# Prefix sums on TensorE, the first expert's list in two halves, and its turns in two PSUM banks

### What does this kernel compute?

```python
def expert_choice_moe(h, w_router, w1, w3, w2):
    B, L, D = h.shape
    cap = EC_CAPACITY * L // N_EXPERTS            # 2 * 2048 // 16 = 256
    aff = jax.nn.softmax((h @ w_router).astype(jnp.float32), axis=-1)
    gates, idx = lax.top_k(jnp.swapaxes(aff, 1, 2), cap)
    xin = jax.vmap(lambda hb, ib: hb[ib])(h, idx)
    hid = jax.nn.silu(jnp.einsum('becd,edf->becf', xin, w1)) * jnp.einsum('becd,edf->becf', xin, w3)
    y = jnp.einsum('becf,efd->becd', hid, w2) * gates[..., None].astype(h.dtype)
    return jax.vmap(lambda yb, ib: jnp.zeros((L, D), yb.dtype).at[ib.reshape(-1)].add(yb.reshape(-1, D)))(y, idx)
```

### What does the change do?

TensorE now adds up the tiles too: 15 more products, each with the masks shifted by one more tile, accumulate into the bank of the places, and 16 narrow products give each expert's total of the first mask alone. VectorE's doubling steps go. The first expert's one-hot is made in three operations (all tiles of the first 128 places, half the tiles of the second 128, the other half), its list is made and read in two halves, and each half's gather is issued by itself. The first expert's four turns alternate between two PSUM banks. The waits of the later experts are only renumbered; their work is as before. The size of one scratch tile changes and two go.

```diff
@@ -789,12 +787,14 @@
             pool.indirect_dma_start(out=b.gathered[:, h], out_offset=None, in_=d.h2,
                                     in_offset=bass.IndirectOffsetOnAxis(ap=b.idx_next[:, h:h + 1], axis=0)).then_inc(s.gathered[h], 16)
 
-    pool.wait_ge(s.idx_ready, 1)
-    gather()
+    for h in range(2):
+        pool.wait_ge(s.idx_ready, h + 1)
+        pool.indirect_dma_start(out=b.gathered[:, h], out_offset=None, in_=d.h2,
+                                in_offset=bass.IndirectOffsetOnAxis(ap=b.idx_next[:, h:h + 1], axis=0)).then_inc(s.gathered[h], 16)
     free = FREE3 + 24 * NCH
     with pool.Fori(0, E - LATE) as i:
 
-        pool_wait(pool, s, s.idx_ready, i + 2)
+        pool_wait(pool, s, s.idx_ready, i + 3)
         pool_wait(pool, s, s.turned_full, i * 4 + 4)
         gather()
         for h in range(2):
@@ -805,7 +805,7 @@
                                     in_=b.y_t[:, h], in_offset=None, compute_op=ALU.add).then_inc(s.scattered, 16)
 
     def gather_next(e):
-        pool_wait(pool, s, s.idx_ready, e + 2)
+        pool_wait(pool, s, s.idx_ready, e + 3)
         pool_wait(pool, s, s.turned_full, e * 4 + 4)
         gather()
 
@@ -1057,19 +1057,29 @@
     pe.transpose(b.turned[:, 0:P], b.thr_wide, b.ident).then_inc(s.count_full, 1)
     pe.wait_ge(s.masks_ready, 2)
     masks = b.masks.rearrange("p m e t -> p (m e t)")
-    pe.matmul(b.aux[0], b.lower_b, masks, start=True, stop=True).then_inc(s.places_full, 1)
-    pe.matmul(b.aux[1], b.ones_b, masks, start=True, stop=True).then_inc(s.totals_full, 1)
+    for t in range(TILES):
+        mm = pe.matmul(b.aux[1][:, 0:E], b.ones_b, b.masks[:, 0, :, t], start=t == 0, stop=t == TILES - 1)
+    mm.then_inc(s.totals_full, 1)
+    places = b.aux[0].rearrange("p (e t) -> p e t", t=TILES)
+    pe.matmul(b.aux[0], b.lower_b, masks, start=True, stop=False)
+    every = b.masks.rearrange("p m e t -> p (m e) t")
+    for step in range(1, TILES):
+        mm = pe.matmul(places[:, :, step:], b.ones_b, every[:, :, 0:TILES - step], start=False, stop=step == TILES - 1)
+    mm.then_inc(s.places_full, 1)
 
 
 def tensor_experts(pe, b, s, main, blocks, take_block, product, next_main):
 
+    def list_half(e, h):
+        for tile in range(TILES):
+            mm = pe.matmul(b.score[:, h * 8:h * 8 + 5], b.onehot[:, tile, h * P:(h + 1) * P],
+                           b.values[:, bass.ds(e, 1), tile, :].rearrange("p o v -> p (o v)"), start=tile == 0, stop=tile == TILES - 1)
+        return mm
+
     def make_list(e):
-        pe.wait_ge(s.onehot_ready, e + 1)
-        for h in range(2):
-            for tile in range(TILES):
-                mm = pe.matmul(b.score[:, h * 8:h * 8 + 5], b.onehot[:, tile, h * P:(h + 1) * P],
-                               b.values[:, bass.ds(e, 1), tile, :].rearrange("p o v -> p (o v)"), start=tile == 0, stop=tile == TILES - 1)
-        mm.then_inc(s.list_full, 1)
+        pe.wait_ge(s.onehot_ready, e + 2)
+        list_half(e, 0)
+        list_half(e, 1).then_inc(s.list_full, 1)
 
     def turn(q, e):
 
@@ -1081,10 +1091,19 @@
             mm = pe.transpose(b.turned[:, k * P:(k + 1) * P], b.gathered[:, h, (4 * half + k) * P:(4 * half + k + 1) * P], b.ident)
         mm.then_inc(s.turned_full, 1)
 
-    pe.wait_ge(s.place_ready, 1)
-    make_list(0)
+    pe.wait_ge(s.place_ready, 2)
+    pe.wait_ge(s.onehot_ready, 1)
+    list_half(0, 0).then_inc(s.list_full, 1)
+    pe.wait_ge(s.onehot_ready, 2)
+    list_half(0, 1).then_inc(s.list_full, 1)
     for q in range(4):
-        turn(q, 0)
+        if q % 2 == 0:
+            pe.wait_ge(s.gathered[q // 2], 16)
+        if q >= 2:
+            pe.wait_ge(s.xin_ready, q - 1)
+        for k in range(4):
+            mm = pe.transpose([b.turned, b.aux[0]][q % 2][:, k * P:(k + 1) * P], b.gathered[:, q // 2, (4 * (q % 2) + k) * P:(4 * (q % 2) + k + 1) * P], b.ident)
+        mm.then_inc(s.turned_full, 1)
     def expert(e, more):
         pe.wait_ge(s.xin_ready, e * 4 + 4)
         for j in range(8):
@@ -1402,13 +1421,13 @@
     main = Count()
     main.n = FREE3 + 24 * NCH
 
-    def input_hi(q, e):
+    def input_hi(q, e, bank=b.turned):
         act.wait_ge(s.turned_full, e * 4 + (q + 1))
         act.activation(b.xin_hi[:, 4 * (q % 2):4 * (q % 2) + 4, q // 2 * P:(q // 2 + 1) * P],
-                       b.turned.rearrange("p (k c) -> p k c", k=4), ACT.Copy).then_inc(s.xin_hi_done, 1)
+                       bank.rearrange("p (k c) -> p k c", k=4), ACT.Copy).then_inc(s.xin_hi_done, 1)
 
     for q in range(4):
-        input_hi(q, 0)
+        input_hi(q, 0, [b.turned, b.aux[0]][q % 2])
     def root(a, e, k):
         act.wait_ge(s.f_ms, k + 1)
         act.activation(b.f_root[:, a:e], b.f_ms[:, a:e], ACT.Sqrt).then_inc(s.f_sqrt, 1)
@@ -1846,27 +1865,20 @@
     for v in range(2):
         done(dve.tensor_copy(value(v), b.ids[:, :, v].unsqueeze(1).to_broadcast([P, E, TILES])))
 
+    seq = float(SEQ)
+    above = b.aux[0].rearrange("p (e t) -> p e t", t=TILES)
     dve.wait_ge(s.totals_full, 1)
-    done(dve.tensor_copy(b.total, b.aux[1].rearrange("p (e t) -> p e t", t=TILES)))
-    src, bufs = b.total, [b.sum_a, b.sum_b]
-    for n, step in enumerate((1, 2, 4, 8)):
-        o = bufs[n % 2]
-        done(dve.tensor_copy(o[:, :, 0:step], src[:, :, 0:step]))
-        done(dve.tensor_tensor(o[:, :, step:], src[:, :, step:], src[:, :, 0:TILES - step], ALU.add))
-        src = o
-    done(dve.tensor_tensor(b.sum_a, b.sum_b, b.total, ALU.subtract))
+    done(dve.tensor_scalar(b.total, b.aux[1][:, 0:E], seq, None, ALU.subtract))
     dve.wait_ge(s.places_full, 1)
-    done(dve.tensor_tensor(b.above, b.aux[0].rearrange("p (e t) -> p e t", t=TILES), b.sum_a, ALU.add))
-
-    done(dve.tensor_tensor(b.above[:, E:], b.above[:, E:], b.sum_b[:, 0:E, TILES - 1:TILES].to_broadcast([P, E, TILES]), ALU.add))
-    for m in range(2):
-        half = b.above[:, m * E:(m + 1) * E]
-        done(dve.scalar_tensor_tensor(out=half, in0=half, scalar=float(SEQ), in1=b.masks[:, m], op0=ALU.subtract, op1=ALU.mult))
-    done(dve.scalar_tensor_tensor(out=b.place[:, 0:E], in0=b.above[:, 0:E], scalar=float(SEQ), in1=b.above[:, E:], op0=ALU.add, op1=ALU.add))
+    done(dve.tensor_tensor(b.above[:, E:], above[:, E:], b.total.unsqueeze(2).to_broadcast([P, E, TILES]), ALU.add))
+    dve.scalar_tensor_tensor(out=b.above[:, 0:E], in0=above[:, 0:E], scalar=seq, in1=b.masks[:, 0], op0=ALU.subtract, op1=ALU.mult).then_inc(s.place_ready, 1)
+    done(dve.tensor_tensor(b.above[:, E:], b.above[:, E:], b.masks[:, 1], ALU.mult))
+    dve.wait_ge(s.place_ready, 1)
+    done(dve.scalar_tensor_tensor(out=b.place[:, 0:E], in0=b.above[:, 0:E], scalar=seq, in1=b.above[:, E:], op0=ALU.add, op1=ALU.add))
 
     done(dve.tensor_copy(b.place[:, E], b.place[:, 0]))
     dve.tensor_copy(b.values[:, E], b.values[:, 0]).then_inc(s.place_ready, 1)
-    dve.wait_ge(s.place_ready, 1)
+    dve.wait_ge(s.place_ready, 2)
 
 
 def vector_experts(dve, b, s, split_lo, los, done, link):
@@ -1881,7 +1893,7 @@
 
     def read_list(e):
 
-        dve.wait_ge(s.list_full, e + 1)
+        dve.wait_ge(s.list_full, e + 2)
         r = b.score[:, 0:16].rearrange("p (h v) -> p h v", h=2)
         done(dve.tensor_copy(b.list_next.rearrange("p (h v) -> p h v", h=2), r[:, :, 0:4:3]))
         n = b.list_next.rearrange("p (h v) -> p h v", h=2)
@@ -1890,19 +1902,38 @@
         done(dve.tensor_tensor(b.gate_next, b.gate_sum, r[:, :, 4], ALU.add))
         dve.tensor_copy(b.idx_next, b.idx_f).then_inc(s.idx_ready, 1)
 
-    def input_lo(q, e):
+    def input_lo(q, e, bank=b.turned):
         dve.wait_ge(s.xin_hi_done, e * 4 + (q + 1))
         at = (slice(None), slice(4 * (q % 2), 4 * (q % 2) + 4), slice(q // 2 * P, (q // 2 + 1) * P))
-        dve.tensor_tensor(b.xin_lo[at], b.turned.rearrange("p (k c) -> p k c", k=4), b.xin_hi[at].bitcast(F32), ALU.subtract).then_inc(s.xin_ready, 1)
+        dve.tensor_tensor(b.xin_lo[at], bank.rearrange("p (k c) -> p k c", k=4), b.xin_hi[at].bitcast(F32), ALU.subtract).then_inc(s.xin_ready, 1)
 
     def hidden_lo(j, i):
         dve.wait_ge(s.hid_hi_done, i * 8 + (j + 1))
         dve.tensor_tensor(b.hid_lo[:, j, :], b.hid[:, j % 2, :], b.hid_hi[:, j, :].bitcast(F32), ALU.subtract).then_inc(s.hid_ready, 1)
 
-    one_hot(0)
-    read_list(0)
+    def hot(tiles, cols):
+        return dve.tensor_tensor(b.onehot[:, tiles, cols], b.iota[:, cols].unsqueeze(1).to_broadcast([P, tiles.stop - tiles.start, P]),
+                                 b.place[:, 0, tiles].unsqueeze(2).to_broadcast([P, tiles.stop - tiles.start, P]), ALU.is_equal)
+
+    lists = b.score[:, 0:16].rearrange("p (h v) -> p h v", h=2)
+    chosen = b.list_next.rearrange("p (h v) -> p h v", h=2)
+
+    def read_rows(h):
+        done(dve.tensor_copy(chosen[:, h], lists[:, h, 0:4:3]))
+        done(dve.scalar_tensor_tensor(out=b.idx_f[:, h:h + 1], in0=chosen[:, h, 0:1], scalar=float(P), in1=lists[:, h, 1:2], op0=ALU.mult, op1=ALU.add))
```

(17 more changed lines are left out.)

### What does the profiler show before the change?

The page is one execution under the profiler, slowest core; times in us unless marked ns, Lnnn a source line. Parts: engine busy times, 40 slices in busy tenths (PEclk is TensorE's granted clock), DMA queues, the critical chain, the costliest instruction groups (busy, mean ns, idle before and its releaser), DMA issues.

```text
span 3506.1 us, 47738 instructions
## 1 busy us (share of the span) xinstructions
PE 3141.8 (90%) x16829; PEld 2529.0 (72%) x16830; DVE 1850.2 (53%) x2593; ACT 1367.7 (39%) x1962; POOL 282.9 (8%) x400
## 2 busy tenths in 40 slices
PE   5789999999398799999999997639999999999996
PEld 2377777777122588788787885239999999999996
DVE  6445756565133334335334334466666666666774
ACT  3533333333254323323223223314445444544653
POOL 1100000000100100100101001000001000100021
PEclk9899999999699899999999998769999999999998
DMA  4842323334677523524424324516666666667885
GB/s 158 319 155 99 123 93 129 103 119 125 236 214 223 210 96 116 179 96 133 163 90 159 137 96 150 196 48 202 214 201 207 211 212 199 203 214 248 291 294 180
DMA packets 163662, 599.56 MB, mean 171 GB/s; under 512 B 19006, under 2 KB 19646, under 8 KB 158702
## 3 DMA queue, kind: packets, MB, share of 16 engines
q1 hardware_dynamic: 115968, 406.29, 34.7%
q0 software_dynamic: 47568, 191.59, 16.7%
HBM read 495.04 MB, written 104.86 MB: 171 GB/s over the span
## 4 chain that ended last, share of the span: by engine, by line
PE 74%; DMA 8%; DVE 8%; issue 6%; ACT 3%; POOLq 1%; POOL 1%; ACTq 0%; DVEq 0%; SPq 0%
PE psum L892 22%; PE psum L894 22%; PE psum L893 22%; PE psum L1228 2%; PE psum L1234 2%; DMA decay<-in_decay_dram 1%; DMA a_u_scratch<-au_stage 1%; PE psum L1081 1%; ACT w_hi L1263 1%; DMA acc_scratch<-y_t,idx_late 1%; DMA piece<-br_scratch 1%; DVE small L1763 1%; ACT prob L1380 1%; DMA acc_scratch<-x_res 1%; DMA acc_scratch<-y_late,idx_late 0%
## 5 line engine op out<-in xcount | busy, mean ns | idle before, releaser
L1606 DVE TENSOR_TENSOR w_lo<-w_raw,w_hi 128x1024 fp32r<-128x1024 f32 x664 | 812.2, 1224 | 721.5 <-ACT w_hi L1263 704.2
L1263 ACT ACTIVATE w_hi<-w_raw 128x1024 fp32r<-128x1024 f32 x664 | 698.0, 1052 | 363.0 <-PE psum L894 347.4
L892 PE MATMUL psum<-xin_lo,w_hi 128*128 128x256 f32 x2048 | 582.3, 284 | 11.9 <-DVE w_lo L1606 10.3
L894 PE MATMUL psum<-xin_hi,w_lo 128*128 128x256 f32 x2048 | 581.5, 284 | 0.0
L892 PE MATMUL psum<-h_lo,w_hi 128*128 128x512 f32 x1408 | 561.0, 398 | 20.4 <-DVE h_lo L1707 15.2
L893 PE MATMUL psum<-xin_hi,w_hi 128*128 128x256 f32 x2048 | 579.0, 283 | 0.0
L894 PE MATMUL psum<-h_hi,w_lo 128*128 128x512 f32 x1408 | 557.7, 396 | 4.7 <-issue 4.7
L893 PE MATMUL psum<-h_hi,w_hi 128*128 128x512 f32 x1408 | 557.9, 396 | 0.0
L892 PEld LDWEIGHTS psum<-xin_lo,w_hi 128*128 128x128 f32 x2048 | 388.7, 190 | 13.2 <-DVE w_lo L1606 10.5
L893 PEld LDWEIGHTS psum<-xin_hi,w_hi 128*128 128x128 f32 x2048 | 388.6, 190 | 0.6
L894 PEld LDWEIGHTS psum<-xin_hi,w_lo 128*128 128x128 f32 x2048 | 387.5, 189 | 0.0
(11 more groups left out here) (331 smaller groups left out, 4207.3 us busy)
## 6 DMA issues: line engine op xcount, KB each, us to landing
w_raw<-in_moe_blocks_dram SPq DMA_DIRECT2D x380, 512.0 KB, 4.2
w_raw<-in_p_blocks_dram SPq DMA_DIRECT2D x260, 512.0 KB, 3.5
piece<-br_scratch POOLq DMA_DIRECT2D x30, 512.0 KB, 5.9
hT_scratch<-h_stage POOLq DMA_DIRECT2D x5, 2048.0 KB, 13.7
h_raw<-hT_scratch POOLq DMA_DIRECT2D x20, 512.0 KB, 6.4
piece<-hT_scratch POOLq DMA_DIRECT2D x20, 512.0 KB, 8.3
x_in<-in_x_dram POOLq DMA_DIRECT2D x16, 512.0 KB, 5.0
decay<-in_decay_dram POOLq DMA_DIRECT2D x8, 1024.0 KB, 9.3
```

Source lines behind the costliest of these rows:

```text
L892: pe.matmul(o, a[0], c[1], start=first, stop=False)
L894: return pe.matmul(o, a[1], c[0], start=False, stop=last)
L1263: act.activation(b.whi[slot], b.raw[slot], ACT.Copy).then_inc(s.hi_ready, 1)
L1606: dve.tensor_tensor(b.wlo[slot], b.raw[slot], b.whi[slot].bitcast(F32), ALU.subtract).then_inc(s.w_ready, 1)
```

### What were the times without the change?

| what | value |
|---|---|
| three runs, median (lowest to highest) | 3510.85 us (3509.07 to 3513.81) |
| the profiled execution, its own time | 3507.78 us |
| its span in the trace | 3506.1 us |
| its mean granted TensorE clock | 0.955 |
| PE / DVE / ACT / POOL busy | 3141.8 / 1850.2 / 1367.7 / 282.9 us |
| ScalarE, high part of one turn (L1407) | 0.60 us |
| VectorE, low part of one turn (L1896) | 0.69 us |
| TensorE, 32 products of one list (L1070) | 1.00 us |
| gap of TensorE before the list, with the one-hot as releaser | 15.04 us |

### What happened to the run time?

About level: a run takes 0.27% less time than it did.

| | before | changed |
|---|---|---|
| first comparison, median (lowest to highest), 12 runs each | 3516.72 us (3508.39 to 3522.90) | 3505.93 us (3500.53 to 3509.47) |
| ratio, 95% interval | | 0.9973 (0.9963 to 0.9983) |
| span of the profiled execution | 3506.1 us | 3502.0 us |
| mean granted TensorE clock | 0.955 | 0.957 |
| from the copy of the thresholds to the first expert product | 34.02 us | 22.96 us |

The account below looks back on a forecast made before the run. A serial chain (choosing tokens, first expert's list, gather, turns) was taken to delay the end one for one. Prefix sums (4.8 us), first list (2.6) and turns brought experts 11.5 us earlier in all: 3499 us, 3494 to 3504 in eight of ten cases.

Parts of the forecast that it names:

- Adding up the tile totals on TensorE: Prefix sums before the first one-hot: VectorE's 7.90 us falls to some 2.5, one-hot starts 4.8 us earlier, at 2317.3.
- First list: From the first expert's one-hot start to its index: 3.95 us instead of 6.55 through halves, a gain of 2.6 us.
- Turns: First expert's four turns, 10.36 us before: with two banks the third starts with its rows, experts start near 2332.1 us.
- The other side: First expert products stay at half clock for some 200 more, losing about 18 us, time 3518 us; slower given 0.04.

### Why was the prediction close in its sum and wrong in its time?

**The main cause of the measured gain** is the shorter serial chain between the search for the thresholds and the first expert product: 34.02 us before, 22.96 us after, and 34.04 and 22.98 us in second traces of the two kernels. These 11.06 us are 0.31% of the time; the comparisons gave ratios of 0.9973 (0.9963 to 0.9983) and 0.9971 (0.9962 to 0.9981), which hold it. The prediction was a chain shorter by 11.5 us, a ratio of 3499 / 3510.85 = 0.9966, which they hold as well.

**The step that failed is the level from which the sum was taken.** The prediction subtracted 11.5 us from 3510.85 us, the median of three runs that lay within 5 us of each other, and gave the result 5 us to either side. The nine runs that followed of the same unchanged kernel have a median of 3517.59 us, all twelve 3516.72, and thirteen further ones beside a second comparison 3514.75. With the level of the twelve the forecast gain leads to 3505.2 us, and 3505.93 was measured. The traces say where the level moves, ahead of the changed stretch and behind it. The copy of the thresholds, where that stretch begins, started at 2309.57 and 2314.63 us in two traces of the unchanged kernel, and between 2309.57 and 2322.71 us in eight traces of kernels whose instructions ahead of it are the same. What follows the first expert product took 1162.5 and 1159.0 us in the two traces of the unchanged kernel, and 1159.0 to 1165.0 us in all eight. The lengths of the changed stretch repeat to 0.02 us. A range of 10 us was too narrow for that: the unchanged kernel's own twelve runs span 14.5 us.

Point by point:

- *Adding up the tile totals on TensorE, forecast to bring the first one-hot forward by 4.8 us.* Measured 5.14 us in the changed kernel; with this part of the change alone, 5.26 us. The forecast took TensorE's 15 products at the lower level of the clock (1.2 of 2.4 GHz), 3.2 us, and had them end 5.43 us after the copy of the thresholds (2315.0 against 2309.57), with VectorE waiting 0.6 us. They ended 5.16 us after it and VectorE waited 0.43 us, for the granted clock rose from 0.50 to 1.00 with the last seven products to go. Those have 896 columns. At the lower level, where 512 columns took 0.43 us in the same trace, they would have needed some 0.75 us; they took 0.45, so the estimate is 0.3 us. So nearly all of the 0.3 us gained beyond the forecast is the clock's, which the forecast did not reckon with: that is luck.
- *First list, forecast to bring both the first index and the first rows forward by 2.6 us.* Up to the index it was close (2.55 us). Up to the first turn only 1.89 us came: GpSimd's issue of the first gather took 1.75 us instead of 1.03, since VectorE was making the last part of the one-hot beside it. With that part moved ahead of the issue, it took 1.02 us. This term was mis-sized by 0.7 us. The trace of the kernel before has such a case: for a later expert, one issue that began while VectorE was at a weight's low part took 1.65 us (at 3305.12 us).
- *Turns, forecast to fall from 10.36 to 6.3 us.* Measured 6.33 us, 6.16 with the two banks alone. That the second half's rows set the start of the third turn was also as forecast; where the two banks alone are put into the kernel before and its two gathers are issued one behind the other, VectorE's low part sets it.
- *The sum of the parts.* Put alone into the kernel before, they shortened the stretch by 5.25, 1.68 and 3.91 us, 10.84 together; the whole change gave 11.06. They add up because each shortens another piece of one serial chain. Against the forecast of 11.5 us the first list's 0.7 us too little and the prefix sums' 0.3 us too much cancel in part.
- *The other side: a loss of 18 us, to 3518 us (3499 + 18 is 3517), if the first products stayed at half clock for some 200 more.* It did not come. The first products ran at the lower level of the clock (granted clock 0.50) in both kernels, and only a few more of them in the changed one. Products of the kernel before at the change of level, from the timeline:
```profile
2347.38 0.41 PE L894 MATMUL psum<-xin_hi,w_lo 128*128 128x256 f32 x1
...
2347.79 0.28 PE L893 MATMUL psum<-xin_hi,w_hi 128*128 128x256 f32 x1
```

  The same of the changed kernel:
```profile
2345.17 0.41 PE L894 MATMUL psum<-xin_hi,w_lo 128*128 128x256 f32 x1
...
2345.55 0.28 PE L893 MATMUL psum<-xin_hi,w_hi 128*128 128x256 f32 x1
```
  The full clock came 4.2 us after the first expert product before and 5.45 us after it in the changed kernel. At 0.21 us from product to product at the lower level and 0.12 at the higher, the 1.25 us are some six products and 0.5 us. That is too little to see in the length of the rest, 1162.5 and 1161.9 us.

**What stays open.** Whether the change also moves the head of the program by a microsecond or two. The changed kernel came to the copy of the thresholds at 2317.14 and 2320.28 us, later than both traces of the unchanged one; but with the two banks alone that was at 2322.71 us and with the prefix sums alone at 2314.59 us, and nothing was tried that would separate a small shift from this spread. The intervals of the time comparisons reach from a gain of 6 to one of 13 us and leave room for it. Why the head and the rest vary was not tried either: of the 5.1 us between the two traces of the unchanged kernel, 1.2 us were there at ScalarE's first high part of the merged branches (1241.2 and 1242.4 us) and 4.4 us at the router's first transposes (2196.6 and 2201.0 us).

### What carries over to other kernels?

A serial stretch with one engine at work at a time can be summed up from single durations: here 11.5 us were forecast and 11.06 measured, two misses of opposite sign included. What it loses the end loses, as far as the spread lets one see (a gain of 6 to 13 us by the two comparisons). The total in absolute microseconds is another matter: measure the stretch between two events of the same trace, forecast a ratio, and give the range the spread of the unchanged kernel's own runs. When a list is cut in halves so that a transfer can start early, ask what the engine that issues the transfer shares with the one that makes the second half.

### What did the runs show of the hardware that was not expected?

GpSimd's issue of the first indirect gather of 128 rows took 1.02 to 1.03 us with no one-hot of VectorE beside it, and 1.75 us in all three traces in which a one-hot of VectorE (a compare of two tiles in SBUF, 1.22 us) ran when it began. It ended 0.90 us after the one-hot's end in the changed kernel (2328.82 + 1.75 against 2328.45 + 1.22), 0.91 us with the list in halves alone and 0.90 us in the second trace of the changed kernel: as if most of its work had stood still until VectorE was through. The one-hot took as long as with no issue beside it (1.22 us against 4.69 - 3.43 = 1.26, a gap of some 0.03 us included).

The gathers of the later experts show that the order decides. The second gather of the second expert met the same VectorE operation in the trace of the kernel before
```profile
2382.10 0.94 POOL L789 DMA_INDIRECT gathered<-h_scratch,idx_next  x1 [0.31 <-issue]
...
2382.18 1.23 DVE L1606 TENSOR_TENSOR w_lo<-w_raw,w_hi 128x1024 fp32r<-128x1024 f32 x1 [0.53 <-ACT w_hi L1263]
```
and in that of the changed kernel:
```profile
2379.23 1.23 DVE L1625 TENSOR_TENSOR w_lo<-w_raw,w_hi 128x1024 fp32r<-128x1024 f32 x1 [0.52 <-ACT w_hi L1282]
2379.38 1.89 POOL L787 DMA_INDIRECT gathered<-h_scratch,idx_next  x1 [0.30 <-issue]
```
Begun 0.07 us before the operation, the issue took 0.94 us; begun 0.15 us after it, 1.89 us. The eight traces hold 256 such issues. In all 14 that began with at least 0.8 us of a VectorE operation with both inputs in SBUF still to run, the issue took 1.65 to 1.89 us and ended 0.81 to 0.91 us behind that operation. In all 101 where such an operation began 0.04 to 0.20 us after the issue, it took 0.94 to 0.97 us.

The Trainium skill, "SBUF — State Buffer", section "Who interferes with whom", says that a VectorE instruction with two SBUF inputs contends with a GpSimd instruction that reads SBUF, and that the one issued first decides who waits. The traces agree for GpSimd, with 1.75 against 1.02 us and the 0.8 to 0.9 us behind the VectorE operation's end; a VectorE operation that came second was not seen to wait (1.23 us in either order). That it is the reading of the indices that waits, no run here separates.
